# Three key chunks moved forward, a folded forget projection, a maximum in the set-up, and a sample product behind its section's first block

**Profile.** One profiled execution on the slowest core, in us unless ns is written; L12 is line 12 of the kernel. 1 busy time (PEld: TensorE's weight loads), 2 busy tenths in 40 slices (PEclk: granted clock), 3 DMA queues, 4 the chain that ended last, 5 costly groups with the idle time before them and its releaser, 6 DMA issues.

```text
span 898.3 us, 9756 instructions
## 1 busy us (share of the span) xinstructions
PE 764.2 (85%) x3872; PEld 361.6 (40%) x3872; DVE 532.6 (59%) x659; ACT 171.3 (19%) x359; POOL 260.4 (29%) x271
## 2 busy tenths in 40 slices
PE   4979999789999999998997897858999888879720
PEld 1623333234444443334432434335555555545400
DVE  3196896878489997598799812561333222222238
ACT  3200211021131233132301210322111111111002
POOL 2462124334244342222355400002232212212100
PEclk9889999999999995585599798658999999999975
DMA  8999599998988999999989937655999999999733
GB/s 347 396 409 406 208 352 362 416 417 339 369 306 293 385 376 419 386 399 419 370 307 416 421 122 302 258 214 196 410 408 410 411 409 411 410 410 406 282 151 155
DMA packets 67140, 311.80 MB, mean 347 GB/s; under 512 B 12195, under 2 KB 12687, under 8 KB 42006
## 3 DMA queue, kind: packets, MB, share of 16 engines
q1 hardware_dynamic: 39994, 161.11, 45.6%
q0 software_dynamic: 24496, 145.65, 41.1%
q10 hardware_dynamic: 2604, 4.40, 1.3%
HBM read 304.42 MB, written 14.98 MB: 356 GB/s over the span
## 4 chain that ended last, share of the span: by engine, by line
PE 42%; DMA 25%; DVE 22%; issue 5%; SPq 3%; ACT 2%; POOL 1%; ACTq 0%; POOLq 0%; DVEq 0%
PE bank L556 8%; DVE R_kv L1512 6%; PE bank L974 6%; DMA R_kv<-in_w_expert_up_dram 5%; DVE R_sc L1514 5%; PE bank L521 4%; DMA R_kv<-in_cache_v_dram,kv_index 4%; PE bank L811 3%; PE bank L998 3%; DMA R_w<-in_w_expert_up_dram 3%; DMA R_q<-in_w_expert_up_dram 3%; DMA R_cm<-in_w_ada_dram 3%; DMA R_cm<-in_w_expert_up_dram 3%; PE bank L394 2%; DMA R_kv<-in_w_ada_dram 2%
## 5 line engine op out<-in xcount | busy, mean ns | idle before, releaser
L556 PE MATMUL bank<-R_h,R_w 128*128 128x512 f32 x320 | 145.2, 603 | 0.0
L1514 DVE TENSOR_REDUCE R_sc<-R_kv 128x32 f32<-128x2048 f32 x61 | 139.5, 2286 | 2.1
L2132 POOL DMA_INDIRECT R_kv<-in_cache_k_dram,kv_index x61 | 86.2, 1413 | 171.0 <-DVE R_sc L1514 102.5
L1512 DVE TENSOR_TENSOR R_kv<-R_kv,R_m 128x2048 f32<-128x2048 f32 x53 | 121.3, 2289 | 16.0 <-DMA R_kv<-in_cache_k_dram,kv_index 15.9
L2132 POOL DMA_INDIRECT R_kv<-in_cache_v_dram,kv_index x59 | 64.8, 1098 | 125.5 <-DVE R_sc L1514 65.6
L556 PEld LDWEIGHTS bank<-R_h,R_w 128*128 128x128 f32 x320 | 59.3, 192 | 76.5 <-issue 75.4
L2194 POOL DMA_INDIRECT expert_rows_scratch<-R_h,R_m x32 | 32.1, 1004 | 186.6 <-DVE R_h L1988 186.6
L521 PE MATMUL bank<-R_kv,R_sc 128*8 128x512 f32 x472 | 72.9, 705 | 12.9 <-DMA R_kv<-in_cache_v_dram,kv_index 12.9
L1979 DVE COPY R_h<-bank 128x128 f32<-128x128 f32 x32 | 9.3, 292 | 103.0 <-PE bank L990 103.0
L1983 DVE SCALAR_TENSOR_TENSOR R_h<-bank,R_m 128x512 f32<-128x512 f32 x32 | 24.0, 751 | 72.1 <-PE bank L998 72.1
L976 PE MATMUL bank<-R_kv,R_h 128*64 128x256 f32 x208 | 49.0, 390 | 0.0
(11 more groups left out here) (377 smaller groups left out, 1267.5 us busy)
## 6 DMA issues: line engine op xcount, KB each, us to landing
R_cm<-in_w_ada_dram SPq DMA_DIRECT2D x19, 1024.0 KB, 9.5
R_kv<-in_w_expert_up_dram SPq DMA_DIRECT2D x13, 1024.0 KB, 22.9
R_kv<-in_w_expert_down_dram SPq DMA_DIRECT2D x13, 1024.0 KB, 22.5
R_w<-in_w_in_dram SPq DMA_DIRECT2D x12, 1024.0 KB, 11.8
R_w<-in_w_ada_final_dram SPq DMA_DIRECT2D x8, 1024.0 KB, 9.5
R_q<-in_w_expert_gate_dram SPq DMA_DIRECT2D x7, 1024.0 KB, 16.1
R_q<-in_w_expert_up_dram SPq DMA_DIRECT2D x7, 1024.0 KB, 22.6
R_q<-in_w_expert_down_dram SPq DMA_DIRECT2D x7, 1024.0 KB, 21.8
```

What stands on the lines that cost most here:

```text
L556: last = nc.tensor.matmul(out, l, r, start=(k == 0), stop=(k == KD - 1))
L1512: V.tensor_tensor(keys[:, :, :], keys[:, :, :], spread(q, [P, CH, HW]), ALU.mult).then_inc(S["k_products"], 1)
L1514: V.reduce_sum(scores[:, b, s * CH:(s + 1) * CH, :], keys.rearrange("p r (h d) -> p r h d", h=H), AX.X)\
L2132: pool.indirect_dma_start(kv_flat[ring_slot[g]][:, :], None, k_rows if kind == "k" else v_rows, bass.IndirectOffsetOnAxis(kv_index[:, n:n ...
```

**Timings so far.**

| what | us |
|---|---|
| median of 3 runs | 898.41 |
| lowest, highest | 895.85, 902.39 |
| the profiled execution: its own span | 898.3 |
| PE (TensorE) busy | 764.2 (85%) |
| DVE (VectorE) busy | 532.6 (59%) |
| POOL (GpSimd) busy | 260.4 (29%) |
| read from and written to HBM | 304.42 MB and 14.98 MB |

**Reference program.**

```python
proj = h @ w_in                       # q, k, v, f (8 columns), u, gate_b, gate_c
logf = log_sigmoid(f + b_forget)
# sample b attends its 4096 cached rows through page_table, and its own new row
s = einsum('bqhd,bkhd->bhqk', q, k_all) * HEAD_DIM ** -0.5
s = s + cq - ck                       # cumulative sums of logf
p = softmax(s, axis=-1)
o = einsum('bhqk,bkhd->bqhd', p, v_all)
# prompt: the same, causal, in blocks of 128 queries
# short convolution of 3 taps on gate_c * u, times gate_b; RMS norms; concat @ w_out
# then router, top-1 of 4 groups, top-2 of 8 experts; final norm
```

**Modification.** Two more key chunks are used in attention steps 3 and 6 and one more before the steps; the loads' order follows the keys' count instead of fixed numbers, and the two late buffers come in at place 105 instead of 100. The maxima and their shifts and exponentials take other steps. The forget projection (8 output columns) is made as eight matmuls of 32 columns into four row groups of a bank, copied out and summed by one matmul with `sel8`. A `partition_all_reduce` on a small tile is done in the set-up. In a convolution section the sample product comes before block 2 instead of before block 0.

```diff
--- before.py
+++ after.py
@@ -167,7 +167,6 @@
         v_new = view(R_m, 1544, [HW], B)
         cum = view(R_m, 2064, [T], H)
         o_v = view(R_m, 2064, [HW])
-        w_f = view(R_m, 2576, [KD, H])
         u_part = view(R_m, 2640, [HW])
         s_part = u_part
         qk_new = view(R_m, 3152, [2, HW], B)
@@ -196,6 +195,8 @@
         tail = view(R_t, 3504, [B, H])
         small = sb("small", [P, 96])
         state_t = view(small, 0, [C4, B, 2])
+        w_f = view(small, 0, [KD, H])
+        warm = view(R_t, 3392, [H])
         y_tmp = view(small, 64, [C4, B])
         o_t, o_q, o_r = (view(R_m, 2640 + 32 * i, [C4, B]) for i in range(3))
         places = [(R_kv, i * CH * HW) for i in range(RING)] + [(R_q, i * CH * HW) for i in range(2)]
@@ -324,6 +325,14 @@
         def step_values(w):
             return 2 if w % 6 == 5 else 1
 
+        K_PROMPT = 22
+
+        def step_keys(w):
+            return 2 if w in (3, 6) else 1
+
+        def keys_after(w):
+            return K_PROMPT + sum(step_keys(i) for i in range(w + 1))
+
 
         CONV_IN_STEP = {0: (3, (0, 1)), 1: (3, (2,)), 2: (3, (3, 4)), 3: (3, (5,)), 4: (3, (6, 7)),
                         5: (4, (0,)), 6: (4, (1, 2)), 7: (4, (3,)), 8: (4, (4,)), 9: (4, (5,)), 10: (4, (6, 7)),
@@ -335,25 +344,27 @@
         LAST_ADA_AT = range(19, 27)
         OWN_AT = {4: 0, 11: 1, 18: 2, 25: 3, 31: 4}
         COLS_AT = {5: 0, 12: 1, 19: 2, 26: 3}
-        EXP_AT = {5: 2, 13: 3, 21: 4, 29: 5}
+        COLS_BACK_AT = {7: 0, 14: 1, 21: 2, 28: 3}
+        TOP_AT = {1: 2, 8: 3, 16: 4, 24: 5}
+        SHIFT_AT = {2: 2, 9: 3, 17: 4, 25: 5}
+        EXP_AT = {3: 2, 10: 3, 18: 4, 26: 5}
         LATE = (0, 1, 2, 3, NT)
 
         in_step = [w for w in range(NT * H) for _ in range(step_values(w))]
 
         def value_at(m):
             if m < V_PROMPT:
-                return 14.5 + 1.1 * m
+                return 15.5 + 1.1 * m
             if m < V_PROMPT + len(in_step):
-                return 21.5 + in_step[m - V_PROMPT]
+                return keys_after(in_step[m - V_PROMPT]) - 0.5
             if m < NKV - NCH:
-                n = m - V_PROMPT - len(in_step)
-                return 53.0 + 0.8 * n if n < 6 else 58.0 + 0.75 * (n - 6)
+                return keys_after(NT * H - 1) + 0.57 * (m - V_PROMPT - len(in_step))
             return 64.0 + 0.5 * (m - NKV + NCH)
 
         order = sorted([(float(n), 0, n) for n in range(NKV)] + [(value_at(m) + 0.3, 1, m) for m in range(NKV)])
         kv_seq = [(("k", "v")[kind], i) for _, kind, i in order]
         kv_place = {kv: g for g, kv in enumerate(kv_seq)}
-        WIDE = 100
+        WIDE = 105
 
         ring_slot, ring_turn, ring_prev = [], [], []
         for g in range(2 * NKV):
@@ -364,7 +375,7 @@
             ring_prev.append(same[-1] if same else None)
 
         def top_after(b):
-            return (12, 17)[b] if b < 2 else 8 * b + 7
+            return (13, 18)[b] if b < 2 else 8 * b + 7
 
         turn_after = {}
         for b in range(B):
@@ -593,14 +604,19 @@
 
             pe.wait_ge(S["side_loaded"], 32)
             pe.wait_ge(S["row_evac"], 2)
+            for half in range(2):
+                for j in range(4):
+                    k = 4 * half + j
+                    last = nc.tensor.matmul(bank[4][32 * j:32 * j + 32, :], small[:, k * H:k * H + 32], h_t[:, k, 0:T],
+                                            start=(half == 0), stop=(half == 1))
+            last.then_inc(S["f_done"], 1)
             for k in range(KD):
-                nc.tensor.matmul(bank[4][0:H, :], w_f[:, k, :], h_t[:, k, 0:T], start=(k == 0), stop=(k == KD - 1))
-            for k in range(KD):
-                last = nc.tensor.matmul(bank[6][0:H, 0:B], w_f[:, k, :], h_t[:, k, T:T + B],
-                                        start=(k == 0), stop=(k == KD - 1))
-            last.then_inc(S["f_done"], 1)
+                nc.tensor.matmul(bank[6][0:H, 0:B], w_f[:, k, :], h_t[:, k, T:T + B],
+                                 start=(k == 0), stop=(k == KD - 1))
 
             sample_section(1, bank[7])
+            pe.wait_ge(S["ln_ready"], 1)
+            nc.tensor.matmul(bank[4][0:H, :], sel8[:, :], s_part[:, :], start=True, stop=True).then_inc(S["f_done"], 1)
             prompt_section(1)
 
             pe.wait_ge(S["lf_ready"], 1)
@@ -770,10 +786,10 @@
                     score_pair((w + 1) // 2)
                 if w in CONV_IN_STEP:
                     s, blocks = CONV_IN_STEP[w]
-                    if 0 in blocks:
-                        take(0, ("samp_evac", s + 1))
-                        sample_section(s, bank[0])
                     for i in blocks:
+                        if i == 2:
+                            take(0, ("samp_evac", s + 1))
+                            sample_section(s, bank[0])
                         conv_block(s, i)
                     if 7 in blocks:
                         sample_columns(s)
@@ -1127,6 +1143,8 @@
             def new_rows(s):
                 act.wait_ge(S["samp_done"], s + 1)
                 act.wait_ge(S["row_done"], s + 1)
+                if s == 1:
+                    act.wait_ge(S["f_done"], 2)
                 copy(s_part[:, :], bank[7][:, :]).then_inc(S["samp_evac"], 1)
                 act.wait_ge(S["row_done"], s + 2)
                 new = qk_new[:, 1, :] if s == 1 else v_new[:, :]
@@ -1137,6 +1155,8 @@
 
             for m in range(4):
                 section_out(0, m)
+            act.wait_ge(S["f_done"], 1)
+            copy(s_part[:, :], bank[4][:, :]).then_inc(S["ln_ready"], 1)
             new_rows(1)
             act.wait_ge(S["f_taken"], 1)
             step(nc.scalar.activation(f_a[:, :], f_a[:, :], ACT.Exp, scale=-1.0))
@@ -1263,7 +1283,7 @@
                     soft(w + 1)
                 if w in CONV_IN_STEP:
                     s, blocks = CONV_IN_STEP[w]
-                    if 0 in blocks:
+                    if 2 in blocks:
                         sample_part(s)
                     if s == 3:
                         for i in blocks:
@@ -1564,19 +1584,19 @@
             k_chunks(1)
             decay_step(1)
             k_chunks(1)
-
-            dve.wait_ge(S["f_done"], 1)
+            decay_step(2)
+            k_chunks(1)
+
+            dve.wait_ge(S["f_done"], 2)
             V.tensor_scalar(f_t[:, 0:T], bank[4][0:H, :], b_f[:, 0:1], None, ALU.add)
             step(V.tensor_scalar(f_t[:, T:T + B], bank[6][0:H, 0:B], b_f[:, 0:1], None, ALU.add))
             step(V.tensor_scalar(f_a[:, :], f_t[:, :], -1.0, None, ALU.mult))
             V.tensor_tensor(f_a[:, :], f_a[:, :], f_t[:, :], ALU.max).then_inc(S["f_taken"], 1)
-            decay_step(2)
-            k_chunks(1)
             decay_step(3)
             k_chunks(1)
             decay_step(4)
             k_chunks(1)
-            dve.wait_ge(S["ln_ready"], 1)
+            dve.wait_ge(S["ln_ready"], 2)
             step(V.scalar_tensor_tensor(f_t[:, :], f_t[:, :], 0.0, f_a[:, :], ALU.min, ALU.subtract))
             step(V.tensor_tensor_scan(cum[:, :], f_t[:, 0:T], f_t[:, 0:T], 0.0, ALU.add, ALU.bypass))
             V.tensor_scalar(neg_cum_b[:, 0:T], cum[:, :], -1.0, None, ALU.mult)
@@ -1587,7 +1607,7 @@
             step(V.tensor_tensor(decay[:, :, 0:PPP - 1, :], decay[:, :, 1:PPP, :],
                                  spread(tail[:, :, :].rearrange("p b (o h) -> p b o h", o=1), [P, B, PPP - 1, H]), ALU.add))
             step(V.tensor_copy(decay[:, :, PPP - 1, :], tail[:, :, :]))
-            k_chunks(1)
+            k_chunks(2)
 
             dve.wait_ge(S["row_evac"], 3)
             step(V.tensor_tensor(qk_prod[:, :], qk_new[:, 0, :], qk_new[:, 1, :], ALU.mult))
@@ -1608,7 +1628,7 @@
             sample_top(1)
             k_chunks(1)
             sample_shift(1)
-            k_chunks(2)
+            k_chunks(K_PROMPT - next_k[0])
 
             def gate_in(m):
                 dve.wait_ge(S["acc_done"], 16 + m + 1)
@@ -1734,7 +1754,7 @@
                     spread_scale(w - 23)
                 if w in (29, 30, 31):
                     conv_norm(w - 29)
-                k_chunks(1)
+                k_chunks(step_keys(w))
                 if w % 2 and w + 1 < NT * H:
                     row_max(w + 1)
                     row_max(w + 2)
@@ -1747,13 +1767,13 @@
                     sample_taps()
                 if w == 26:
                     conv_roots()
-                if w in (2, 10, 18, 26):
-                    sample_top(2 + w // 8)
-                if w in (3, 11, 19, 27):
-                    sample_shift(2 + w // 8)
-                if w in (7, 14, 21, 28):
-                    own_columns(w // 7 - 1)
-                    sample_sum(w // 7 - 1)
+                if w in TOP_AT:
+                    sample_top(TOP_AT[w])
+                if w in SHIFT_AT:
+                    sample_shift(SHIFT_AT[w])
+                if w in COLS_BACK_AT:
+                    own_columns(COLS_BACK_AT[w])
+                    sample_sum(COLS_BACK_AT[w])
```

(6 more changed lines are left out.)

**Effect.** Slower: a run takes 1.0% more time than it did.

| what | us |
|---|---|
| changed kernel, median of 4 runs | 907.43 |
| lowest, highest | 904.91, 910.38 |
| kernel before, 4 runs beside it, median | 897.25 |
| ratio changed / before | 1.0103, 95% interval 1.0061 to 1.0145 |
| the profiled execution: its own span | 903.7 |

The account below looks back on a forecast made before the run. Transfers, close to their limit for most of the first 500 us and binding the expert stage, were the bound; 5 + 4 us, plus perhaps 3 us, less some 2 us taken back, made 10 us less: 888 us, range 876 to 899.

Parts of the forecast that it names:

- About 5 us less: Forget projection: 16 matmuls, 6.85 us, folded to the cost of eight, 1.00 us, plus a copy and small product.
- I count 4 us: GpSimd's first maximum over partitions: its 9.54 us stall should go when done in the set-up; 4 us of it counted.
- the 9 us that the prediction added up for the two: Folded forget projection and set-up maximum together: 5 + 4 us of earlier progress.
- 13.5 us of VectorE in the tail, perhaps 3 us beyond that: After attention: three key chunks leave, 4.5 us of VectorE each; perhaps 3 us gained beyond the fold and set-up maximum.
- the 3 MB: Bytes of the three key chunks, to be moved earlier, about 8 us; pays only where the other gains make room.
- The sample product, counted as nothing: Convolution sections: moving the sample product behind the first block was given no effect on the time.
- The rival that the prediction named: Attention steps 3 and 6 lengthen by 4.5 us each, no tail gain: 905 us; slower by over 1%: 0.10.
- The expert stage only follows: Expert stage: bound by transfers, DMA share 1.02, so it only starts earlier.

**Why the prediction was wrong.**

It forecast 888 us and a gain of 10 us; the kernel takes 907.43 us against 897.25 us, ratio 1.0103 (1.0061 to 1.0145).

**What failed first: the maxima's new places were not checked against the keys' new places.** The prediction went through the fold, the set-up maximum, the key chunks and the sample product, and had no term for when GpSimd waits for VectorE's part of a sample's maximum (`sample_top`), so it put this cost at nothing. This is the main cause of the outcome. The last keys of samples 3, 4 and 5 moved from steps 10, 18 and 26 to steps 7, 15 and 23, and GpSimd takes up a maximum once such a key's buffer is loaded again; VectorE's part moved only to steps 8, 16 and 24, one step behind. GpSimd in the changed kernel stands 37.0 us in front of its maxima over the partitions (9.43, 6.19, 13.45 and 6.62 us for samples 3 to 6, and 1.3 us for sample 2), in the kernel before 5.4 us apart from a first-use stall; GpSimd also issues the cache gathers, in program order, and so the transfers fall to 0.43, 0.65 and 0.81 of their time in the 10 us stretches around the first three of them, and a lead of 3.5 MB at 250 us is gone at 430 us. With the maxima of samples 3 to 6 set behind the next key's gather in the changed kernel and nothing else altered, the ratio to the kernel before was 1.0000 (0.9961 to 1.0040): the loss of about 9 us is gone. With VectorE's part for samples 3 to 5 alone one step late in the kernel before, GpSimd stood 33.9 us and the ratio was 1.0130 (1.0046 to 1.0213). The loss is shown in both directions. That the predicted gain of 10 us did not come even then is answered by the next three points. The Trainium skill, page "Trainium Architecture — The Big Picture", section "Inside one NeuronCore", says that each engine has its own instruction stream and that engines meet only through semaphores; the trace agrees, and adds the cost: one 0.36 us instruction that is not ready holds the whole stream of gathers behind it for 9.43 us.

**"About 5 us less" by the fold: the engine's time was right, the path was not.** TensorE's projection with 512 columns fell from 6.85 us to about 1.7 us, but TensorE then waited 5.09 us for the second half of the next section's weights; the section's first block starts 2.45 us earlier in the changed kernel (92.53 against 94.98 us), and 0.5 us earlier with only the fold and the set-up maximum in, where the wait was 6.02 us. The chain of waits of the changed kernel shows the new limit (start us, us, what):

```profile
73.63 15.63 DMA R_w<-in_w_in_dram
89.31 1.94 PE bank L484 x8
91.25 1.35 PE bank L619 x2
92.60 7.06 PE bank L567 x16
```

The prediction also counted wrong: the row's x16 is two records for each of the eight float32 matmuls in the source, and the 1.00 us of "x8" was four matmuls. Eight would be about 2 us by that row, and 1.7 us were measured. The slip is small beside the wait.

**"I count 4 us" for the first maximum's stall: it went, and nothing measurable came of it.** The 9.6 us stall before GpSimd's first maximum is gone, and the set-up takes it where GpSimd waits anyway (8.42 us at 9 to 18 us). Yet fold and set-up maximum alone gave a ratio of 1.0000 (0.9957 to 1.0044): the 9 us that the prediction added up for the two do not arrive at the end, at most about 4 us by the interval. In that kernel attention begins at 185.99 us instead of 186.35 us. The Trainium skill, page "GPSIMD Engine Reference", section "Instruction dispatch", states that the first call to a freshly loaded kernel pays a load of about 6 us that no instruction in the profile shows; the trace agrees on the kind, an idle gap of "issue" between MODIFY_POOL_CONFIG (136.3 us in the kernel before) and the maximum, and measures 8.4 to 10.6 us here.

**"13.5 us of VectorE in the tail, perhaps 3 us beyond that": nothing came of it that can be measured.** The prediction took three key chunks out of the stretch behind attention and hoped for 3 us beyond the other gains. With GpSimd's waits removed, the ratio is 1.0000 (0.9961 to 1.0040) with two of the chunks in the steps and 1.0011 (0.9975 to 1.0048) with these two put back behind them. In the traces the stretch from the last softmax to the router's tables is 168.8 us in the changed kernel, 176.1 us in the kernel before, but 167.1 us with the fold and the set-up maximum alone, where no key was moved; a shorter tail by the moved keys is not shown. The 32 steps take 248.5 us instead of 235.4 us, 242.5 us with the waits removed and 241.7 us with the two chunks put back as well. That the 3 MB must be moved at another time was said in the prediction; that the gains listed would make room for them was the error, since those gains did not arrive. Why the steps stay 6 to 7 us longer without the waits is open. A wait that the change brought in lies in them: TensorE stands 3.9 us (7.0 us with the chunks put back) for ScalarE's copy of the moved sample product, whose bank the next block needs. How much of it reaches the end was not measured.

**The sample product, counted as nothing:** put first again in the changed kernel, the ratio was 1.0186 (1.0113 to 1.0259), which overlaps the changed kernel's interval. It is not the cause of the loss; its gain, if any, is not settled. Behind block 1 it makes TensorE wait 4.4 us for its copy; put first, it makes TensorE wait 11.6 us in the steps for the section's weights (0.2 us in the kernel before).

**The rival that the prediction named came near in time (905 us) by luck.** It had steps 3 and 6 longer by their second key chunk. From the first softmax to the ninth, steps 3 and 6 among them, the changed kernel takes 63.8 us, the kernel before 62.3 us: 1.5 us of the 13.1 us. With one key chunk in every step the stretch took 64.9 us, so the second chunks do not show in it. The other 11.6 us come later; 6 us of the steps' length went with GpSimd's waits.

**The expert stage only follows**, as said: transfers at 1.02 of their time and 410 GB/s in both kernels from 700 to 800 us, and 302.9 against 300.5 us from the router's tables to the end.

**What to carry to other kernels.**

An engine that issues transfers in program order must not come to an instruction before what that waits for is done: whenever work is moved, look up in which step each instruction of that stream that is not a transfer becomes ready. Count an engine's saving as time only after reading what that engine waits for next; here a transfer ended behind the shortened work and took it back. And before a stage's length in one trace is read as a gain or a loss, look at the same stage in kernels where the change is not in: here the tail was as short in a kernel with no key moved.

**What the runs showed of the hardware.**

- A small maximum over the partitions on GpSimd takes 0.32 to 2.43 us, but the first in a program is preceded by 8.4 to 10.6 us in which nothing is issued. It comes once: after one in the set-up, no later one has it.
- The transfers hold 410 to 424 GB/s in the fullest stretches (410 from 700 to 800 us, 424 in the seventh of the 40 slices of the changed kernel). The Trainium skill, page "HBM Reference", section "Specifications (TRN2)", gives about 425 GB/s for a core streaming alone; the fullest slices here come to it.
- From 340 to 430 us the mean granted clock is 0.61 in the kernel before, with TensorE busy 85.5 of 90 us, and 0.73 in the changed one, with 73.9 us. In the kernel before it is 0.50, the lower of its two levels (1.2 of 2.4 GHz), from 340 to 380 us, after 1.00 from 300 to 340 us with TensorE busy 9.08 to 10.00 of each 10 us. It is 0.72 also with the fold and the set-up maximum alone, where TensorE was busy 80.2 us and GpSimd had no new waits. So a fuller clock may give back a part of what the waits cost, but that is not shown, and a slower clock itself makes the same matmuls busy for longer: eight records of a value chunk's product took 1.04 us at 1.00 (302.64 us) and 1.90 us at 0.50 (356.50 us).
